# Down weights of the steady turns issued from ScalarE's queue instead of SyncE's in a two-layer encoder with a mixture of experts

### Which function is being tuned?

```python
def swiglu(x, w_gate_up, w_down):
    gate, up = jnp.split(x @ w_gate_up, 2, axis=-1)      # w_gate_up: 1024 x 512, w_down: 256 x 1024
    return (jax.nn.silu(gate) * up) @ w_down

def moe(x, w_router, bias, w_gate_up, w_down, ws_gate_up, ws_down):
    B, S, D = x.shape
    xf = x.reshape(B * S, D)
    idx, w = route(xf, w_router, bias)                   # top 8 of 64 experts for each token
    y = routed_experts(xf, idx, w, w_gate_up, w_down) + swiglu(xf, ws_gate_up, ws_down)
    return y.reshape(B, S, D)
```

### What does the change do?

For the steady turns 1 to 10, and the first group of turn 11, SyncE no longer issues the downs. ScalarE does, on its own queue: in each step, behind `high_part(g, 1)`, the copy that waits for dn_ps of group g, it reads the experts of the next turn from `order` and issues the loads into the slots that group g has just left. SyncE still issues all gates, the downs of the first turn and those of the last group. ScalarE's loop is one turn shorter and the last two turns are written out, as they issue fewer loads.

```diff
--- before.py
+++ after.py
@@ -338,6 +338,10 @@
             return w.rearrange("(p j) n -> p (j n)", j=FT)
 
 
+        def expert_of(engine, place):
+            return engine.value_load(order[0:1, place:place + 1] if isinstance(place, int) else order[0:1, bass.ds(place, 1)],
+                                     min_val=0, max_val=NE - 1)
+
         def last_use(k):
 
             name, layer, c = ITEMS[k]
@@ -384,8 +388,7 @@
                     sp.dma_start(down_of(1 + 2 * p + i), expert_dn(layer, 2 * p + i)).then_inc(dn_in[1 + 2 * p + i], 16)
 
             def expert_at(place):
-                return sp.value_load(order[0:1, place:place + 1] if isinstance(place, int) else order[0:1, bass.ds(place, 1)],
-                                     min_val=0, max_val=NE - 1)
+                return expert_of(sp, place)
 
             def load_first_turn(layer):
 
@@ -429,9 +432,6 @@
                 sp.wait_ge(gu_ps, g - 1)
                 for s in slots:
                     sp.dma_start(gate_up_of(s), expert_gu(layer, e[s])).then_inc(gu_in[s], 16)
-                sp.wait_ge(dn_ps, g * 2 - 2)
-                for s in slots:
-                    sp.dma_start(down_of(s), expert_dn(layer, e[s])).then_inc(dn_in[s], 16)
 
             def load_last_group(layer):
 
@@ -1349,7 +1349,14 @@
                         gathered(g + 2, 2 + half)
                     placed(g + 2, 0, columns_of(2))
 
-                def step(it, u, last=False):
+                def load_downs(it, u):
+
+                    slots = (0, 1, 2) if u == 0 else (3, 4)
+                    for s in slots:
+                        e = expert_of(act, it * TURN + (TURN + FIXED + s))
+                        act.dma_start(down_of(s), expert_dn(layer, e)).then_inc(dn_in[s], 16)
+
+                def step(it, u, last=False, loads=True):
                     g = it * 2 + (base + 2 + u)
                     ahead = u == 1 and not last
                     gate_silu(g, u)
@@ -1364,16 +1371,21 @@
                         high_part(g, half)
                         if ahead:
                             gathered(g + 1, 2 + half)
+                    if loads:
+                        load_downs(it, u)
                     if ahead:
                         placed(g + 1, 0, columns_of(2))
 
                 shared_silu(0)
                 first_groups()
-                with act.Fori(0, TURNS - 1) as it:
+                act.wait_ge(order_ok, layer + 1)
+                with act.Fori(0, TURNS - 2) as it:
                     for u in range(2):
                         step(it, u)
-                step(TURNS - 1, 0)
-                step(TURNS - 1, 1, last=True)
+                step(TURNS - 2, 0)
+                step(TURNS - 2, 1, loads=False)
+                step(TURNS - 1, 0, loads=False)
+                step(TURNS - 1, 1, last=True, loads=False)
 
                 s = OV[layer]
                 act.wait_ge(ovf_ok, layer + 1)
```

### Where does the old version spend its time?

One profiled execution on the slowest core, in us unless ns is written; L12 is line 12 of the kernel. 1 busy time (PEld: TensorE's weight loads), 2 busy tenths in 40 slices (PEclk: granted clock), 3 DMA queues, 4 the chain that ended last, 5 costly groups with the idle time before them and its releaser, 6 DMA issues.

```text
span 1321.6 us, 19306 instructions
## 1 busy us (share of the span) xinstructions
PE 1230.3 (93%) x7481; PEld 624.6 (47%) x7482; DVE 290.9 (22%) x662; ACT 317.3 (24%) x753; POOL 0.2 (0%) x4
## 2 busy tenths in 40 slices
PE   8998999999999889899799999999999998898996
PEld 3444445444444434444378554454444444344442
DVE  1223441111111101101305833511111111111013
ACT  1234222212222112221114531222122221122211
POOL 0000000000000000000000000000000000000000
PEclk9999999999999989999899999999999999899998
DMA  7363659999999999999763337699999999999994
GB/s 283 129 255 131 265 193 361 423 427 425 424 424 425 425 427 425 423 426 423 304 237 129 129 121 280 228 368 423 427 425 422 424 428 425 425 424 423 429 421 170
DMA packets 63904, 455.12 MB, mean 344 GB/s; under 512 B 5728, under 2 KB 6128, under 8 KB 30576
## 3 DMA queue, kind: packets, MB, share of 16 engines
q1 hardware_dynamic: 63856, 454.44, 84.0%
HBM read 453.37 MB, written 1.05 MB: 344 GB/s over the span
## 4 chain that ended last, share of the span: by engine, by line
PE 68%; DMA 25%; DVE 3%; ACT 2%; issue 1%; SPq 1%; PEldq 0%; PEld 0%; DVEq 0%
PE ps L763 21%; DMA odd<-in_moe_w_gate_up 13%; DMA w_gu<-in_moe_w_gate_up 12%; PE ps L560 10%; PE ps L802 8%; PE ps L735 5%; PE ps L571 4%; PE ps L813 4%; PE ps L587 4%; PE ps L907 1%; PE ps L778 1%; PE ps L896 1%; PE ps L822 1%; PE ps L545 1%; PE ps L785 1%
## 5 line engine op out<-in xcount | busy, mean ns | idle before, releaser
L1161 ACT ACTIVATE work<-ps 128x256 f32<-128x256 f32 (+3 forms) x252 | 119.7, 476 | 622.1 <-PE ps L763 438.0
L763 PE MATMUL ps<-odd,work 128*64 128x512 f32 x832 | 189.7, 609 | 26.0 <-DMA odd<-in_moe_w_gate_up 26.0
L763 PE MATMUL ps<-stream,work 128*32 128x512 f32 x768 | 179.6, 622 | 20.8 <-DMA w_gu<-in_moe_w_gate_up 18.3
L763 PE MATMUL ps<-w_gu,work 128*32 128x512 f32 x768 | 179.6, 623 | 0.0
L560 PE MATMUL ps<-stream,xT 128*128 128x512 f32 x320 | 147.6, 613 | 3.1 <-ACT xT L1161 1.9
L1824 DVE TENSOR_TENSOR y_lo<-ps,y_hi 128x512 fp32r<-128x512 f32 x104 | 71.9, 692 | 301.1 <-ACT y_hi L1161 301.1
L1819 DVE SCALAR_TENSOR_TENSOR work<-work,small,ps 128x256 f32<-128x256 f32 x52 | 25.0, 481 | 482.1 <-ACT work L1161 466.7
L763 PEld LDWEIGHTS ps<-odd,work 128*64 128x64 f32 x832 | 64.1, 140 | 138.5 <-issue 138.4
L735 PE MATMUL ps<-pick,x_hi 128*128 128x256 f32 x416 | 113.7, 306 | 0.6 <-DVE pick L1700 0.6
L763 PEld LDWEIGHTS ps<-stream,work 128*32 128x32 f32 x768 | 52.4, 114 | 126.4 <-issue 122.5
L735 PEld LDWEIGHTS ps<-pick,x_hi 128*128 128x128 f32 x416 | 78.9, 190 | 62.2 <-issue 62.2
(11 more groups left out here) (217 smaller groups left out, 1035.6 us busy)
## 6 DMA issues: line engine op xcount, KB each, us to landing
w_gu<-in_moe_w_gate_up SPq DMA_DIRECT2D x48, 2048.0 KB, 22.5
odd<-in_moe_w_gate_up SPq DMA_DIRECT2D x44, 2048.0 KB, 24.7
w_dn<-in_moe_w_down SPq DMA_DIRECT2D x52, 1024.0 KB, 25.7
odd<-in_moe_w_down SPq DMA_DIRECT2D x48, 1024.0 KB, 23.0
stream<-in_moe_w_gate_up SPq DMA_DIRECT2D x24, 2048.0 KB, 17.4
stream<-in_moe_w_down SPq DMA_DIRECT2D x24, 1024.0 KB, 23.7
odd<-in_moe_w_gate_up SPq DMA_DIRECT2D x16, 1024.0 KB, 16.1
stream<-in_hgrn_w_in SPq DMA_DIRECT2D x8, 2048.0 KB, 8.1
```

The lines of the kernel that those rows point to most:

```text
L763: t = pe.matmul(ps[a:b, bank, :], xg[:, u, j, a:b], gate_up_of(s)[:, j * BANK:(j + 1) * BANK], start=(j == 0), stop=(j == J - 1))
L1161: return nc.scalar.activation(out_, in_, func, **kw)
```

### How fast was the old version?

| | |
|---|---|
| median of 3 runs | 1323.18 us (1319.81 to 1325.15) |
| the profiled execution, its own time | 1323.38 us |
| its span in the profile | 1321.6 us |
| PE busy | 1230.3 us (93%) |
| ACT busy | 317.3 us (24%) |
| bytes moved by DMA | 455.12 MB, mean 344 GB/s |
| chain that ended last | PE 68%, DMA 25% |

### What was predicted before the run?

The prediction took the steady turns as bound by DMA transfers: 7.4 us later gates, once in each of two layers, 14.8 us, less a little for uneven sharing, about +14, giving 1337 us, range 1326 to 1343.

### What happened to the run time?

The edit cost 0.77% of the run time.

The changed kernel takes 1333.37 us (median of 6 runs, 1329.62 to 1335.59), beside 1323.12 us for the kernel before (6 runs on the same chip, 1319.81 to 1325.15): ratio 1.0077, 95% interval 1.0059 to 1.0094. It is slower by about 10 us. The profiled execution took 1334.44 us, its span is 1332.6 us.

A forecast was written before the change was run, and what follows sets the result against it.

The forecast's parts named there:

- Bound by transfers: In the steady turns DMA engines, at share 1.01 and 425 GB/s, set the pace: 15.7 MB, 37 us a turn.
- Nothing to gain in a turn: In the steady turns, no byte saved, downs end no wait, SyncE not held up: the turn stays at 37 us.
- Paid once in a layer: After the layer's last awaited gates only PE's work follows, so the shift is paid once: two layers, 14.8 us.
- the term: At each layer's last awaited gates: 3.1 MB of downs land first, making the gates 7.4 us later.
- half of 425 GB/s: Downs issued at 594.52, near the layer's end: sharing bandwidth with gates at this rate, they are in by about 610.
- The rival of two queues that keep the engines fuller: Over the steady turns, 1% more than 425 GB/s returns 8 us, giving 1316 us; faster by over 0.5% given 0.08.

### Why was the prediction right, and which of its terms was too large?

The prediction was 1337 us, slower; the measured time is 1333.4 us, ratio 1.0077 (1.0059 to 1.0094).

**The main cause.** The DMA engines are full through all steady turns, and move 425 GB/s whether one queue or two ask for weights; in the later turns PE waits for what they bring. In one queue the weights arrive in the order in which PE uses them: a group's gates (its gate/up weights), then its downs (its down weights). On their own queue the downs come in ahead of gates that were asked for earlier, so each layer's last gates that PE waits for, those of the three-expert group of turn 11, have more bytes ahead of them. That delay goes through to the layer's end, because after that landing the chain is PE's own work. With one queue, ScalarE untouched, and only the three downs of that group issued ahead of its gates, the kernel took 1339.4 us instead of 1322.5. The last turn, from PE's start on the gates of turn 10's three-expert group to its start on those of turn 11's, grew from 36.99 to 44.33 us. With the whole change, but those three downs behind their gates on SyncE's queue again, the kernel took 1323.7 us.

**Bound by transfers: right for the later turns only.** The prediction took all steady turns for bound by their transfers. The engines are full in all of them, but in layer 0 of the kernel before PE first waited for gates at 412 us, and from 360 to 400 us it was busy for 39.48 of 40 us. The forecast doesn't suffer, since the delay is paid at the end of the layer, where PE does wait.

**Nothing to gain in a turn: right.** The prediction said that no byte is saved, that no wait of the kernel before is for downs, and that SyncE isn't held up by them. The last turn is 36.98 us with the change and 36.99 without. In order of total time, what PE waited for in the whole execution (total, times, longest), before:

```profile
PE ps L763 <- DMA odd<-in_moe_w_gate_up: 26.0, 12, 3.2
PE ps L763 <- DMA w_gu<-in_moe_w_gate_up: 18.3, 10, 1.8
```

and with the change:

```profile
PE ps L763 <- DMA w_gu<-in_moe_w_gate_up: 48.5, 15, 4.3
...
PE ps L763 <- DMA odd<-in_moe_w_gate_up: 2.0, 4, 0.7
...
PE ps L802 <- DMA w_dn<-in_moe_w_down: 0.8, 2, 0.4
```

The waits have moved from the groups with two experts (odd) to those with three (w_gu), and are longer in sum, 51.3 us against 44.3. The line to see is the last: for the first time PE also waits for downs, 0.8 us in all.

**Paid once in a layer: right.** PE reached the last gates it waits for 4.44 us late in layer 0, and had been just as late on the same slots' gates at 436, 473, 547 and 584 us of the changed kernel. So the later turns add nothing. With the last three downs put back behind their gates, the last turn shrank to 33.64 us, and the delay was given back.

**The size: the term was too large.** 7.4 us was predicted for each layer, 3.1 MB all ahead of the gates, with "half of 425 GB/s" for the downs. Measured were 4.44 us in layer 0 and 5.28 us in layer 1. Two things hold the downs back. The queues share by packets, not by bytes: where only turn 11's first downs were moved to ScalarE, the two queues sent 251 and 248 packets in 13 us, but 3.69 and 1.87 MB, while the one carried gates and the other downs; for 4 us before, when both carried downs, they had sent 102 and 110 packets, 0.79 and 0.90 MB. So beside gates the downs get a third, 142 GB/s, not half. In the changed kernel they also stand behind earlier downs in their own queue: the first of the three landed 16.5 us after its issue, and 9.3 us where that queue had been empty. Neither alone would have been enough, by an estimate from these rates: the empty queue at a third still brought all three in before the gates, and at half of 425 GB/s the changed kernel's queue would have moved 4.6 MB in the 21.6 us up to the landing, more than the 3.9 MB (3.13 moved and 0.79 left) that it had. So when the last gates landed, 0.79 MB (layer 0) and 0.60 MB (layer 1) of those downs were still to come. That leaves 2.36 and 2.55 MB ahead, 5.6 and 6.0 us. The last step is that in the kernel before, the landing isn't a clean cut either: 11.8 MB should have been left behind it by the list of loads (last gates 4.19, downs 3.15 and 2.10, next layer's first weights 2.10, router 0.26), and 10.82 MB were counted, so about 1.0 MB had gone ahead. After the change that was only some 0.5 MB (9.4 listed, 8.93 counted). Why these bytes go ahead of the landing is not shown. The counted bytes give 4.4 and 5.1 us. When the same three downs alone were moved to ScalarE's queue, with no earlier downs in that queue, all 3.15 MB were in ahead of the gates, the turn grew by 7.3 us, and the kernel took 1340.1 us: the predicted term was right for that kernel.

The Trainium skill, page "DMA: Bandwidth & Descriptors", section "Queues, rings and completion order", says that each engine "round-robins between the queue rows it has work for, at *packet* granularity". By that rule the trace agrees, with its 251 and 248 packets beside gates and 102 and 110 beside downs: equal turns, and unequal bytes only where the packets are unequal.

**The rival of two queues that keep the engines fuller: wrong.** It had put the time at 1316 us. The rate stayed at 425 GB/s and the share at 1.01.

**What is left open.** From the last gates of layer 0 to the first steady issue of layer 1 another 1.33 us were lost (4.44 to 5.77 us late) that no transfer of the change explains. In the same way the medians of the three kernels that send downs ahead of the last gates, and change nothing else, are 2 to 4 us above what their longer last turns explain: 17.5 us over before where two turns lost 14.8, 16.9 where they lost 14.8, 9.0 where they lost 5.0.

The traces show where most of this stands: in stretches of PE's own work that ran at a lower granted clock. Of the 1.33 us, 1.15 are the first 16 matmuls of layer 1's input projection, 10.00 us at a granted clock of 0.71, and 8.85 us at 0.80 before. Where all three downs came in ahead, by either queue, the gate matmuls right behind PE's long wait took 9.65 and 9.69 us at 0.73 in layer 0, instead of 8.77 at 0.81, and 9.06 and 9.03 in layer 1. Where one down did, they took 8.61 and 9.84 us, and the first matmuls of the projection 9.85.

Executions also differ before the change can act. From the first gates that SyncE issues in layer 0's turns to the end of the profiled execution, each kernel took:

| kernel | us | over before |
|---|---|---|
| before | 1093.8 | |
| whole change | 1104.7 | 10.9 |
| whole change, each layer's last three downs behind their gates | 1093.9 | 0.1 |
| only each layer's last three downs on ScalarE's queue | 1109.5 | 15.7 |
| one queue, three downs ahead | 1109.6 | 15.8 |
| one queue, one down ahead | 1101.7 | 7.9 |

So by these stretches, of one execution each, the kernel with the last downs back lost nothing, and the two with three downs ahead lost the same. What no run shows is whether the lower clock follows from the change: each kernel has one profile, and PE's granted clock over the whole execution was 0.972 to 0.980 in all runs of the changed kernels, also in those with the last downs back (0.974 to 0.979), beside 0.979 to 0.983 in the 13 runs of before. Nor do the profiles account for the 1 to 2 us by which the medians of the last four kernels, over that of before, lie above the last column.

### What carries over to other kernels?

When the DMA engines are full, a second queue adds no bandwidth; it only changes what arrives first. Ask then which transfer ends the last wait, and count the bytes that the new order puts ahead of it: that many bytes over the measured rate is the cost, paid once for each stretch that ends in such a wait, however many turns it has. To see how two full queues will share, divide bytes by packets for each, in a stretch in which both have work waiting: here they took equal turns in packets, so the one with the larger packets got more of the bandwidth. Over a long loop the bytes of each queue only tell what the program asked for.

### What did the runs show of the hardware that I hadn't expected?

The sharing by packets: two queues with work sent 251 and 248 packets in the same 13 us and took 66.7% and 34.5% of the engines' time, with mean packets of 14.7 and 7.5 KB; with packets of one size they had taken 47.7% and 54.2%. And the kernel that moved a single group's downs to the second queue in each layer was slower (1340.1 us) than the one that moved those of 21 groups (1333.4 us). An empty queue let its first transfer in after 9.3 us and all three ahead of the gates; with earlier downs before it the first took 16.5 us, and 0.79 MB were still to come when the gates were in.
